# A weight ring of sixteen 512 KB slots in place of eight 1 MB slots

**Trace summary.** The page is one execution under the profiler, slowest core; times in us unless marked ns, Lnnn a source line. Parts: engine busy times, 40 slices in busy tenths (PEclk is TensorE's granted clock), DMA queues, the critical chain, the costliest instruction groups (busy, mean ns, idle before and its releaser), DMA issues.

```text
span 444.9 us, 7901 instructions; the slowest of 8 cores (440.9 to 444.9 us)
## 1 busy us (share of the span) xinstructions
PE 432.0 (97%) x3150; PEld 360.2 (81%) x3150; DVE 314.7 (71%) x537; ACT 271.4 (61%) x423; POOL 2.1 (0%) x11
## 2 busy tenths in 40 slices
PE   6999999999999999999999999999989999999994
PEld 6999888898789877777787777999876887889883
DVE  1877757035655885877779671798976989988893
ACT  3842350034567785676567653668957998868872
POOL 1000000000000000000000000000000000000000
PEclk9899999999999999999999999999999999999998
DMA  7999996043202809778779958998506999999951
GB/s 204 326 261 291 310 325 233 0 161 125 96 1 92 287 21 322 227 274 294 255 267 310 338 203 266 317 349 298 192 1 193 295 344 328 347 334 341 340 221 47
DMA packets 20068, 104.96 MB, mean 236 GB/s; under 512 B 2496, under 2 KB 5440, under 8 KB 8896
## 3 DMA queue, kind: packets, MB, share of 16 engines
q1 hardware_dynamic: 19888, 104.45, 70.8%
q10 hardware_dynamic: 144, 0.00, 0.0%
HBM read 103.93 MB, written 0.52 MB: 235 GB/s over the span
## 4 chain that ended last, share of the span: by engine, by line
PE 85%; ACT 4%; DVE 4%; DMA 4%; issue 2%; SPq 0%; ACTq 0%; DVEq 0%
PE ps L704 13%; PE ps L708 13%; PE ps L705 13%; PE ps L551 9%; PE ps L505 7%; PE ps L732 7%; PE ps L667 4%; PE ps L850 3%; DVE w_lo L1469 3%; DMA wring<-in_w_proj 2%; PE ps L645 2%; PE ps L567 2%; ACT stacked L1198 2%; DMA x_raw<-in_x_band 2%; PE ps L952 2%
## 5 line engine op out<-in xcount | busy, mean ns | idle before, releaser
L1469 DVE TENSOR_TENSOR w_lo<-wring,w_hi 128x1024 fp32r<-128x1024 f32 (+1 forms) x144 | 161.7, 1160 | 29.9 <-ACT w_hi L1083 29.2
L1083 ACT ACTIVATE w_hi<-wring 128x1024 fp32r<-128x1024 f32 (+1 forms) x144 | 140.5, 1013 | 54.0 <-PE ps L708 28.7
L704 PE MATMUL ps<-w_hi,h_hi 128*128 128x512 f32 (+1 forms) x188 | 71.7, 381 | 0.0
L708 PE MATMUL ps<-w_hi,h_lo 128*128 128x512 f32 (+1 forms) x188 | 70.0, 372 | 0.0
L705 PE MATMUL ps<-w_lo,h_hi 128*128 128x512 f32 (+1 forms) x188 | 69.9, 372 | 0.0
L704 PEld LDWEIGHTS ps<-w_hi,h_hi 128*128 128x128 f32 x188 | 35.4, 188 | 8.1 <-issue 2.1
L708 PEld LDWEIGHTS ps<-w_hi,h_lo 128*128 128x128 f32 x188 | 35.4, 188 | 6.3
L705 PEld LDWEIGHTS ps<-w_lo,h_hi 128*128 128x128 f32 x188 | 35.5, 189 | 5.7
L704 PE MATMUL ps<-w_hi,a_hi 128*128 128x512 f32 x88 | 35.4, 402 | 0.0
L708 PE MATMUL ps<-w_hi,a_lo 128*128 128x512 f32 x88 | 34.8, 395 | 0.0
L705 PE MATMUL ps<-w_lo,a_hi 128*128 128x512 f32 x88 | 34.7, 395 | 0.0
(11 more groups left out here) (238 smaller groups left out, 663.0 us busy)
## 6 DMA issues: line engine op xcount, KB each, us to landing
wring<-in_w_up SPq DMA_DIRECT2D x40, 1024.0 KB, 10.9
wring<-in_w_dn SPq DMA_DIRECT2D x22, 1024.0 KB, 13.2
wring<-in_w_mix SPq DMA_DIRECT2D x13, 1024.0 KB, 16.2
wring<-in_w_conv SPq DMA_DIRECT2D x8, 1024.0 KB, 12.6
wring<-in_w_up_last SPq DMA_DIRECT2D x8, 512.0 KB, 10.0
wring<-in_w_proj SPq DMA_DIRECT2D x4, 1024.0 KB, 10.9
x_raw<-in_x_band SPq DMA_DIRECT2D x8, 352.0 KB, 10.4
bias<-in_near SPq DMA_DIRECT2D x1, 1024.0 KB, 16.5
```

Of the source, the lines that this page charges most:

```text
L704: pe.matmul(into, x_hi, w_hi[:, buf, cols], start=start, stop=False)
L708: return pe.matmul(into, x_lo, w_hi[:, buf, cols], start=False, stop=stop)
L1083: se.activation(w_hi[:, buf, 0:words], unit_in(j), ACT.Copy).then_inc(hi_ready, 1)
L1469: ve.tensor_tensor(w_lo[:, buf, 0:words], unit_in(j), w_hi[:, buf, 0:words].bitcast(F32), ALU.subtract).then_inc(lo_ready, 1)
```

**Starting point.**

| | us |
|---|---|
| median of 3 runs | 446.25 |
| the profiled execution | 446.72 |
| its span, slowest core | 444.9 |
| spans of the 8 cores | 440.9 to 444.9 |

**Reference program.**

```python
# D_MODEL = 1024, SEQ = 1024, DEPTH = 2, D_A = D_B = 512, D_FF = 2816
def reference(x, w_in, w_out, ..., g_final):
    for layer in range(DEPTH):
        i = layer // 2
        h = _rmsnorm(x, g_mix[layer])
        if layer % 2 == 0:
            proj = h @ w_in[i]                                   # 1024 x 2560
            u_a, v_a, q_b, k_b, v_b = jnp.split(proj, split_pts, axis=-1)
            y_a = _mixer_a(u_a, v_a, a_ln_g[i], a_ln_b[i], a_ws[i], a_bs[i])
            y_b = _mixer_b(q_b, k_b, v_b, b_rel[i])              # chunk attention
            x = x + jnp.concatenate([y_a, y_b], axis=-1) @ w_out[i]
        else:
            x = x + _conv_module(h, c_w1[i], c_b1[i], c_dw[i], c_bdw[i],
                                 c_ln_g[i], c_ln_b[i], c_w2[i], c_b2[i])
        h = _rmsnorm(x, g_ffn[layer])
        x = x + _swiglu(h, f_wg[layer], f_wu[layer], f_wd[layer])
    return _rmsnorm(x, g_final)

def _conv_module(h, w1, b1, w_dw, b_dw, ln_g, ln_b, w2, b2):
    z = h @ w1 + b1
    a, g = jnp.split(z, 2, axis=-1)
    z = a * jax.nn.sigmoid(g)
    ...  # causal depthwise convolution of width 31, LayerNorm, silu
    return z @ w2 + b2

def _swiglu(h, wg, wu, wd):
    return (jax.nn.silu(h @ wg) * (h @ wu)) @ wd
```

**Change tried.** The ring has sixteen slots of 512 KB. Each unit is a load of its own, with rows of 4 KB, and its slot is freed by that unit's last use alone. The short units of the last feed-forward group stay in pairs, two to a slot, as loads of 512 KB. The weights lie in HBM in the new order. Arithmetic, buffers of `w_hi` and `w_lo`, and the order of all work on the engines stay. Left out of the diff below are the indexes of the products that read the ring (as the one shown for the queries) and the loss of the semaphore `second_loaded`, whose part `w_loaded[0]` takes.

```diff
@@ -53,9 +53,8 @@
 FT = D_FF // P
 EPS = 1e-6
 NEG = -1e30
-SLOTS = 8
-SLOT = 2 * D
-PAIR = 2 * D
+SLOTS = 16
+SLOT = D
 BANK = 512
 RING = 5
 
...
@@ -257,11 +256,11 @@
 
             return j
 
-        loads = [(w_mix[0], second_lo_ready, 1, wa_lo_ready, 1)]
-        loads += [(w_mix[n], wa_lo_ready, count_a(2 * n + 1)) for n in range(1, 6)]
-        loads += [(w_mix[6 + n], q_done, 2 * n + 2) for n in range(2)]
-        loads += [(w_mix[8 + n], fill_done, 2 * n + 2) for n in range(2)]
-        Q_LOAD, U_LOAD, O_LOAD = 6, 8, 10
+        loads = [(w_mix[0], second_lo_ready, 1)]
+        loads += [(w_mix[n], wa_lo_ready, count_a(n)) for n in range(1, 12)]
+        loads += [(w_mix[12 + m], q_done, m + 1) for m in range(MT)]
+        loads += [(w_mix[16 + m], fill_done, m + 1) for m in range(MT)]
+        Q_LOAD, U_LOAD, O_LOAD = 12, 16, 20
 
         def used_a(j):
 
@@ -269,25 +268,34 @@
                 return key_unit, j + 1
             return ((k_done, MT), (va_unit, j - 3), (v_unit, j - 7))[j // 4]
 
-        loads += [(w_mix[10 + n], chunk_done, chunk_at["out"] + 2 * n + 2) for n in range(4)]
-
-
+        loads += [(w_mix[20 + n], chunk_done, chunk_at["out"] + n + 1) for n in range(NT)]
+
+
+
+        LONG_UP, SHORT_UP = NT * (GROUPS - 1), NT // 2
 
         def ffn_loads(layer):
-            return ([w_up[layer, n] for n in range(NT // 2 * (GROUPS - 1))] + [w_up_last[layer, n] for n in range(NT // 2)]
-                    + [w_dn[layer, n] for n in range(FT // 2)])
-
-        splits = ffn_loads(0) + [w_proj[n] for n in range(WHOLE // 2, NT // 2)] + ffn_loads(1)
-        PROJ_UNIT = 2 * len(ffn_loads(0))
+            return ([w_up[layer, n] for n in range(LONG_UP)] + [w_up_last[layer, n] for n in range(SHORT_UP)]
+                    + [w_dn[layer, n] for n in range(FT)])
+
+        DOWN = NT * GROUPS
+        PROJ_UNIT = DOWN + FT
         FFN_UNIT = (0, PROJ_UNIT + NT - WHOLE)
-        DOWN = NT * GROUPS
-        UNITS_ALL = 2 * len(splits)
+        UNITS_ALL = FFN_UNIT[1] + PROJ_UNIT
+
+        def short(j):
+
+            return LONG_UP <= (j if j < PROJ_UNIT else j - FFN_UNIT[1]) < DOWN
+
+        def load_in_ffn(j):
+
+            return j if j < LONG_UP else LONG_UP + (j - LONG_UP) // 2 if j < DOWN else j - SHORT_UP
 
         def low_of(j):
             return lo_ready, j + 1
 
         def unit_words(j):
-            return splits[j // 2].shape[-1] // 2
+            return D // 2 if short(j) else D
 
         HALO_ENDS = (tuple(NT * g + NT - 1 for g in range(WIDE_BLOCKS))
                      + tuple(NT * g + k for g in range(WIDE_BLOCKS, GROUPS) for k in (NT // 2 - 1, NT - 1))
@@ -302,21 +310,35 @@
             at = HALO_ENDS.index(j)
             return range(HALO_ENDS[at - 1] + 1 if at else 0, j + 1)
 
+        def freed(w, units, halo):
+            return (w,) + sum((low_of(j) for j in units), ()) + ((halo_done, halo_blocks(units[-1])) if halo else ())
+
+        def ffn_freed(layer):
+            at, halo, ws = FFN_UNIT[layer], layer == 0, ffn_loads(layer)
+            return ([freed(ws[n], (at + n,), halo) for n in range(LONG_UP)]
+                    + [freed(ws[LONG_UP + n], (at + LONG_UP + 2 * n, at + LONG_UP + 2 * n + 1), halo) for n in range(SHORT_UP)]
+                    + [freed(ws[LONG_UP + SHORT_UP + k], (at + DOWN + k,), halo) for k in range(FT)])
+
         ffn0_load = len(loads)
-        loads += [(w,) + low_of(2 * n) + low_of(2 * n + 1) + (halo_done, halo_blocks(2 * n + 1)) for n, w in enumerate(ffn_loads(0))]
+        loads += ffn_freed(0)
         conv_load = len(loads)
-        loads += [(w_conv[n], chunk_done, chunk_at["conv"] + 2 * n + 2) for n in range(8)]
+        loads += [(w_conv[n], chunk_done, chunk_at["conv"] + n + 1) for n in range(2 * NT)]
         whole_load = len(loads)
-        loads += [(w_proj[n], whole_done, 2 * n + 2) for n in range(WHOLE // 2)]
+        loads += [(w_proj[n], whole_done, n + 1) for n in range(WHOLE)]
         split_load = len(loads)
-        loads += [(w,) + low_of(PROJ_UNIT + 2 * n) + low_of(PROJ_UNIT + 2 * n + 1) for n, w in enumerate(splits[PROJ_UNIT // 2:])]
+        loads += [freed(w_proj[WHOLE + n], (PROJ_UNIT + n,), False) for n in range(NT - WHOLE)]
+        ffn1_load = len(loads)
+        loads += ffn_freed(1)
 
         def load_of(j):
-            return ffn0_load + j // 2 if j < PROJ_UNIT else split_load + (j - PROJ_UNIT) // 2
+            if j < PROJ_UNIT:
+                return ffn0_load + load_in_ffn(j)
+            return split_load + j - PROJ_UNIT if j < FFN_UNIT[1] else ffn1_load + load_in_ffn(j - FFN_UNIT[1])
 
         def unit_in(j):
 
-            return wring[:, load_of(j) % SLOTS, (j % 2) * unit_words(j):(j % 2 + 1) * unit_words(j)]
+            at = j % 2 * unit_words(j) if short(j) else 0
+            return wring[:, load_of(j) % SLOTS, at:at + unit_words(j)]
 
         def width_of(g):
             return min(GROUP, D_FF - g * GROUP)
@@ -413,12 +435,13 @@
             for k in range(NT):
                 sp.dma_start(x_raw[:, k, :], x_band[k]).then_inc(x_loaded[k], 16)
                 if k == 0:
-                    sp.dma_start(wring[:, 0, MIX:D], first[:, MIX:D]).then_inc(second_loaded, 16)
+                    sp.dma_start(wring[:, 0, MIX:D], first[:, MIX:D]).then_inc(w_loaded[0], 16)
                 elif k == 1:
-                    sp.dma_start(wring[:, 0, D:PAIR], first[:, D:PAIR]).then_inc(w_loaded[0], 16)
+                    load(1)
                 elif k == 3:
-                    load(1)
-            for i in range(2, 4):
+                    load(2)
+                    load(3)
+            for i in range(4, 8):
                 load(i)
             sp.dma_start(chan[:, NT:N_COLS], per_channel[:, NT:N_COLS]).then_inc(gains_loaded, 16)
             sp.dma_start(ws[:, :, :], w_ws).then_inc(tables_loaded, 16)
@@ -435,7 +458,7 @@
             sp.dma_start(far_col, far).then_inc(tables_loaded, 16)
             sp.dma_start(hfar_col, halo_far).then_inc(tables_loaded, 16)
             sp.dma_start(valid, halo_valid).then_inc(tables_loaded, 16)
-            for i in range(4, SLOTS):
+            for i in range(8, SLOTS):
                 load(i)
             sp.dma_start(xq[:, :, :], x_query.rearrange("k p t -> p k t")).then_inc(xq_loaded, 16)
             for i in range(SLOTS, len(loads)):
@@ -558,13 +581,13 @@
                         lambda n: pe.wait_ge(k_taken, (4, 4, 2, 2, 1, 1)[n]))
 
             for m in range(MT):
-                w = weights(Q_LOAD + m // 2)
+                w = weights(Q_LOAD + m)
                 if m == 0:
                     pe.wait_ge(va_gelu, 2)
                     pe.wait_ge(xg_ready, 1)
                 at = (m % 2) * QUERIES
                 for k in range(NT):
-                    last = pe.matmul(ps[:, 4 + m // 2, at:at + QUERIES], w[:, (m % 2) * D + k * P:(m % 2) * D + (k + 1) * P],
+                    last = pe.matmul(ps[:, 4 + m // 2, at:at + QUERIES], w[:, k * P:(k + 1) * P],
                                      xg[:, k, :], start=(k == 0), stop=(k == NT - 1))
                 last.then_inc(q_done, 1)
 
...
@@ -1000,11 +1023,10 @@
             def high_a(j, part=slice(0, D), done=wa_hi_ready):
 
                 if j >= 2:
-                    se.wait_ge(w_loaded[j // 2], 16)
+                    se.wait_ge(w_loaded[j], 16)
                 if j >= UNIT_BUFS_A:
                     se.wait_ge(*used_a(j - UNIT_BUFS_A))
-                at = (j % 2) * D
-                se.activation(wa_hi[:, j % UNIT_BUFS_A, part], wring[:, j // 2, at + part.start:at + part.stop], ACT.Copy).then_inc(done, 1)
+                se.activation(wa_hi[:, j % UNIT_BUFS_A, part], wring[:, j, part], ACT.Copy).then_inc(done, 1)
 
             se.wait_ge(first_loaded, 16)
             high_a(0, slice(0, MIX), first_hi_ready)
...
@@ -1724,20 +1745,17 @@
         k, n = w.shape
         return w.reshape(k // P, P, n // P, P).transpose(2, 1, 0, 3).reshape(n // P, P, k)
 
-    def paired(chunks):
-        n, p, k = chunks.shape
-        return chunks.reshape(n // 2, 2, p, k).transpose(0, 2, 1, 3).reshape(n // 2, p, 2 * k)
-
     def by_rows(w):
 
-        return np.asarray(w).reshape(2, 4, P, MIX).transpose(0, 2, 1, 3).reshape(2, P, 4 * MIX)
+        return np.asarray(w).reshape(4, 2, P, MIX).transpose(0, 2, 1, 3).reshape(4, P, 2 * MIX)
 
     def by_groups(wu, wg):
 
         def loads(cols):
             n = cols.stop - cols.start
-            both = np.stack([np.asarray(w)[:, cols].reshape(NT // 2, 2, P, n) for w in (wu, wg)], axis=3)
-            return both.transpose(0, 2, 1, 3, 4).reshape(NT // 2, P, 4 * n)
+            units = D // (2 * n)
+            both = np.stack([np.asarray(w)[:, cols].reshape(NT // units, units, P, n) for w in (wu, wg)], axis=3)
+            return both.transpose(0, 2, 1, 3, 4).reshape(NT // units, P, D)
 
         bounds = [slice(g * GROUP, min((g + 1) * GROUP, D_FF)) for g in range(GROUPS)]
         return np.concatenate([loads(b) for b in bounds[:-1]]), loads(bounds[-1])
```

(36 more changed lines are left out.)

**Outcome.** The edit hardly moved the run time (-0.43%).

| | before | after |
|---|---|---|
| median | 446.28 us (11 runs) | 444.69 us (11 runs) |
| ratio of after to before, 95% interval | | 0.9957 (0.9945 to 0.9969) |
| the profiled execution | 446.72 us | 444.94 us |
| its spans, 8 cores | 440.9 to 444.9 us | 439.3 to 443.2 us |

The change takes 0.43% off the time.

A forecast was written before the change was run, and what follows sets the result against it. TensorE was taken to bound the kernel. Of 1.6 us saved at the first split projection load, 1.1 to 1.2 reach the end: 446.25 - 1.1 = 445.1 us, range 443.5 to 447.2 us.

The forecast's parts named there:

- TensorE bounds almost every stretch, nothing changes there: Whole kernel: TensorE is busy end to end in almost every stretch; bytes and arithmetic stay the same, so nothing counted elsewhere.
- At the start I count nothing, TensorE runs through: Start of the kernel: TensorE was taken to run through, so no gain was counted there.
- 0.5 MB less ahead of the first split projection unit takes 1.6 us from its landing: Convolution stage, first split projection load: 0.52 MB less before its landing, at 320 to 339 GB/s, saves 1.6 us.
- I had let 1.1 to 1.2 through: Convolution stage: with VectorE busy 29.32 of 32 us, 1.1 to 1.2 of the 1.6 us saved reach the end.
- The wait falls from 2.2 to 0.6 us: Convolution stage: ScalarE's wait for the first split projection load falls from 2.2 to about 0.6 us.
- The unit hangs on the fifth chunk of the convolution input's products, no longer the sixth: Convolution stage: the first split projection unit's load waits for the fifth chunk, no longer the sixth; no separate size given.
- Rows of 4 KB move at 5% less, the last feed-forward layer slows, 448.3 us: Saturated transfers, 347 to 396 us: 5% lower rate makes loads 2.5 us late, TensorE stands, 448.3 us; slower 0.18.

**Why the prediction was right in time and only half right in cause.**

I had forecast 445.1 us from 446.25, 1.1 us less; the change brought 444.69 from 446.28, and 443.47 from 445.44 when it was run again (ratios 0.9957 and 0.9946). The main cause is two landings. The first is the first weight load at the start, whose rows now lie 4 KB apart: with that alone put into the kernel before, the ratio was 0.9979. The second is the first split projection unit in the convolution stage, which no longer waits for its neighbour: with that wait put back into the changed kernel, the time rose from 443.47 to 445.59 us. In the mean span of all cores over all runs the start alone is worth 0.7 us (442.38 to 441.69) and the rest of the change without it 0.6 us (442.38 to 441.81), so by this the two weigh about the same; taken away from the whole change, the second costs more (1.65 us, 440.59 to 442.24).

Below, the first norm's root is when ScalarE begins the square root of the first norm, and the stage runs from the square root at the start of the convolution stage to that of the convolution's own normalization.

- **"TensorE bounds almost every stretch, nothing changes there": right.** Between the first norm and the convolution stage all kernels took 248.1 to 248.2 us.
- **"At the start I count nothing, TensorE runs through": this step failed.** TensorE first works on 44 products of `ident`, until 8.3 to 9.8 us. When it begins on x then hangs on the first weight and x loads: from 5 to 33 us it idled 0.91 us in the kernel before (mean of the cores), 0.52 in the changed one and 0.13 with the first rows alone changed. With only the first two units laid out as blocks with rows 4 KB apart in the kernel before, the ratio was 0.9979; with them joined again in the changed kernel, as rows 8 KB apart, it went back to 0.9990. The first norm's root stood at 32.0 to 32.3 us, mean of the cores, in all seven traces with 4 KB and at 32.7 to 33.4 in all three with 8 KB: 1.0 us, from means of 32.2 and 33.2, and 0.8 us without the two cores whose clock fell. From 2 to 6 us the cores moved 196 to 214 GB/s, and 155 to 180 with 8 KB. The Trainium skill, "DMA: Bandwidth & Descriptors", section "Latency and other measured facts", tells of rates that fall as the row pitch grows through large powers of two, for pitches from 512 KiB up; the runs here show a lower rate at a pitch of 8 KB than at 4 KB, for the first loads, and nothing of the mechanism.
- **A second price of the late start, which I had not read.** In the slowest core before, 2.09 us without a product were followed by a mean clock of 0.57 from 12 to 16 us, and its first norm's root came 2.2 us after the mean of the others. In the ten traces, 80 cores, this happened on two cores, those with the longest idling at the start (2.09 and 2.64 us); the others idled 1.91 us in all or less and kept a clock of 1.00 there. In the comparisons made for the experiments 19 of 69 runs of the kernel before had a core with a mean clock of 0.994 or less, and none of 16 runs of the changed kernel; of the other kernels 5 of 55 runs with the early start had one, and 4 of 23 with the late. In the comparison with 33 runs of before, 12 such runs took 446.66 us on average, the others 445.49. As the slowest core is the time, this adds to the gain. That the clock of all these runs fell at the start is not shown, as most have no trace.
- **"0.5 MB less ahead of the first split projection unit takes 1.6 us from its landing": the mechanism was right, and its size too.** With that one load cut in two in the kernel before, its first unit landed 1.5 us sooner (16.79 us after the stage's start, and 18.26 uncut). With 4 KB rows and nearly the same releases, loads of 512 KB had the unit in use 2.11 us sooner than loads of 1 MB. In the changed kernel, made to wait for both units, the unit was used 1.37 us later and the stage took 1.25 us longer. Over 64 cores in eight traces 1 us of the unit is 0.86 us of the stage, so 1.6 us of landing would be 1.4 us of the stage, an estimate from these lines, where I had let 1.1 to 1.2 through.
- **"The wait falls from 2.2 to 0.6 us": too much.** On the slowest core of the changed kernel it was 2.5 us. Over the 8 cores it fell from 1.88 to 1.38, and to 0.84 in the second trace of the changed kernel. What I had left out of this sum is the rows: in loads of 1 MB, rows of 4 KB alone made the unit 1.16 us later and the stage 1.07 us longer, and took back all that the start had given (ratio 1.0002). Landing and rows together leave 0.5 and 1.1 us of the stage (45.15 before; 44.67 and 44.02 in the two traces of the changed kernel).
- **"The unit hangs on the fifth chunk of the convolution input's products, no longer the sixth": true, and without an effect that the runs can see.** The load is issued 2.15 us earlier and takes longer to land, 12.41 us and not 10.00 on the slowest cores. With the slots released two at a time again the kernel kept its gain (0.9971, unit at 17.33 us after the stage's start; 17.78 and 17.25 with single releases).
- **"Rows of 4 KB move at 5% less, the last feed-forward layer slows, 448.3 us": did not come.** From 350 to 390 us the cores moved 333 GB/s before and 330 after, the layer took 83.4 us in both, and the wait for the down weights was 3.3 us against 4.2. Rows of 4 KB in loads of 1 MB moved 337 GB/s there; their cost fell in the convolution stage instead. The Trainium skill, "DMA: Bandwidth & Descriptors", section "Bandwidth", advises transfers of 1 MiB or more; the trace agrees in direction: in this stretch the five traces with loads of 512 KB moved 330 to 333 GB/s and the five with 1 MB 333 to 340, 1.7% between the means, and the layer took 83.4 to 83.5 us in all ten.

So that 445.1 us came near was in part luck: the sum held one of two gains, took this one too large for want of the rows, and the other more than made up for it. Three things stay open. Why 4 KB rows in 1 MB loads land later while the rate in the stretch is the same (330 and 328 GB/s). Why splitting the one projection load alone gave nothing (445.05 us against 445.08), though the wait fell by 1.2 us; TensorE's stops before the tap products, up to 1.42 us long on single cores, are a part of it at most. And why the changed kernel with the wait for both units was as slow as the kernel before, with its early start kept. So the second landing is shown by what its loss costs, and not by what it gives alone. Each trace is one execution, and the changed kernel's two differ by 0.65 us in the stage. The halves are therefore known to some 0.3 us only.

**What to carry to other kernels.**

Look at when the bounding engine begins, not only at whether it runs through: where the first load lands after the engine's filler work is done, everything behind it shifts, and on the two cores that idled longest there the clock fell as well. When a load stands on the chain, what counts is how many bytes must land before its first part can be used. The issue 2.15 us earlier gave nothing that could be measured here, so split the load's completion before you free its slot earlier.

**What the runs showed that I had not expected.**

- The spacing of rows in HBM changed the rate of the first loads: 155 to 180 GB/s at 8 KB and 196 to 214 at 4 KB, with the same packets of 2 KB in the first load.
- In the convolution stage, the same bytes as loads of 1 MB in rows of 4 KB were in use 2.11 us later than as loads of 512 KB, and 1.16 us later than in rows of 8 KB.
- TensorE stopped for 1.42 us with no wait in the trace, where only one load was cut in two.
- Of 80 core traces, the two in which TensorE idled longest at the start (2.09 and 2.64 us) are the two with a stretch at the lower clock there.
